# Adding expert rows into a DRAM copy of x by scattering transfers, instead of gathering them into x at the end of each layer

## The chip, the core and the metric

The kernel runs on one core of a Trainium2 chip. The metric is the device time of one execution in microseconds (us). Engines are named as in the profile: PE (TensorE matmuls), PEld (its weight loads), DVE (VectorE), ACT (ScalarE), POOL (GpSimd) and SP (SyncE). SP issues the weight loads on DMA queue q1; POOL issues the row transfers on DMA queue q0. Both queues share the core's 16 DMA engines.

## The reference, cut to what matters

Two layers over x of shape (512 tokens, 1024), float32. The first half of a layer (attention, pooling, convolution, output projection) is untouched by the change. The second half is a two-level mixture of experts:

```python
h2 = rmsnorm(x, norm2_g[l])
# each token picks one of 4 groups, then 2 of that group's 4 experts: 2 of 16 experts
for gi in range(N_GROUPS):
    a = einsum('td,edh->teh', t, w_gate[gi])      # 1024 -> 512
    b = einsum('td,edh->teh', t, w_up[gi])        # 1024 -> 512
    act = silu(a) * b * gate[:, gi, :, None]
    y = y + einsum('teh,ehd->td', act, w_down[gi])  # 512 -> 1024
x = x + y
```

After layer 2 a last rmsnorm is written out.

## The kernel before

**Experts and their rows.** Each of the 16 experts of a layer has 96 slots (`CAP`). For expert e, POOL gathers the 96 rows of h2 from DRAM by a table `tab` in three transfers (`gather`, L578); DVE transposes them (`rows_t`, L1687); PE multiplies by the gate and up weights (`expert_gu`, L797); ACT and DVE make the hidden rows (`silu` L1157, `hidden_t` L1694 and L1700); PE multiplies by the down weights (`expert_down`, L816 for experts 0 to 13, L821 for 14 and 15). PE's order is gu(0), gu(1), down(0), gu(2), down(1) and so on. The rows of slots lie four to a group of 32 partitions: partition 32c+i, group s holds quarter c of the row of slot 32s+i, so every transfer of rows moves pieces of 1 KB.

**Where the results go.** Results of experts 0 to 13 (`STORED` = 14) are copied by ACT from PSUM to `ysb` (`y_rows`, L1164) and stored by POOL in the DRAM tensor `yd` with four plain transfers of 96 KB (`store`, L586). In POOL's program `store(e - 4)` stands between the second and third gather of expert e. When all stores of a layer have landed, POOL issues eight indirect gathers from `yd`, two for each of the four tiles of 128 tokens, by the table `yidx`. Six add into x in SBUF as they land (L611, `compute_op=ALU.add`); the second ones of tiles 0 and 1 go to `late_rows` (L607), and DVE adds them (`add_late`, L1446). A token whose expert is not a stored one reads a row of zeros. Results of experts 14 and 15 stay in SBUF; PE spreads them over the tokens (`last_sums`, L841 and L842) and DVE adds them to x (`add_sum`, L1459), which starts the next norm.

**Weights.** A layer's weights come in pieces of 512 KB: 24 for the input projection (`w_in`), 8 for `w_out`, then k = 0 to 191 for the experts, twelve to an expert, in the order in which PE uses them. SP issues them in that order (`load`, L371), and each load waits until the previous user of its slot is done. Experts' pieces use 24 ring slots and, once, 16 deep ones: pieces 0 to 39 take the slots of `FIRST_SLOTS`, and a piece k from 40 on takes slot (k - 40) mod 24. Slots from 12 on share one landing semaphore by fours, so PE waits for four pieces together there. The last four pieces of a layer, 188 to 191, lie in slots 4 to 7. The next layer's first four pieces take slots 4 to 7 as well, and its fifth piece waits until the last gather into x tile 3 has landed (`yc_in`). Those first four pieces are split into a high and a low part by ACT (`hi`, L396) and DVE (`lo`, L401) at the end of the layer (`next_hi`, `next_lo`), before `add_sum` in DVE's program.

**A branch.** If an expert had over 96 tokens, an extra part would run; in this profile it does not (no load of it appears).

Of the kernel before, what the change touches and what calls it, by code (L numbers as in the profile page):

```python
# [60 lines left out]
FIRST_SLOTS = (*range(RAW + 6), *range(RING_E, FIRST), *range(RAW + 6, RING_E))  # L61
# [8 lines left out]
ZERO_ROW = STORED * CAP  # L70
# [4 lines left out]
LATE = 2  # L75
# [30 lines left out]
C_N = C_QUAD + 1  # L106
# [23 lines left out]
def trunk(nc, t, out):  # L130
    with ExitStack() as ctx:
# [31 lines left out]
        tab_over = sb("tab_over", [P, EXTRA], I32)  # L163
        tabf = sb("tabf", [P, 2 * E])
        warm = sb("warm", [P, 2 + 2 * DEPTH])
        yidx = sb("yidx", [P, 2, TOPE, TT], I32)
# [13 lines left out]
        h2d = [nc.dram_tensor(f"h2_rows{l}", (SEQ, D), F32, kind="Internal").ap() for l in range(DEPTH)]  # L180
        h2q = [rows.rearrange("t (q n) -> (t q) n", q=4) for rows in h2d]
# [30 lines left out]
        late_rows = [ar(A_L, D), ar(A_V, D)]  # L212
# [87 lines left out]
        yc_in = [sem(f"yc_in{tt}") for tt in range(TT)]  # L300
        ysum_ready, late_add = sem("ysum_ready"), sem("late_add")
# [219 lines left out]
        def _(pool):  # L521
# [30 lines left out]
            for l in range(DEPTH):  # L552
# [4 lines left out]
                if l == 0:  # L557
                    pool.wait_ge(sig_set, 2)
                    pool.wait_ge(dve_step, 1)
                    for tile in range(1 + EXTRA):  # L560
                        pool.dma_start(yd[ZERO_ROW + tile * P:ZERO_ROW + (tile + 1) * P, :], zeros).then_inc(y_zero, 16)

# [18 lines left out]
                def store(e):  # L581

                    pool.wait_ge(y_set, STORED * l + e + 1)
                    rows = yd[e * CAP:(e + 1) * CAP, :].rearrange("(s i) (c n) -> c i s n", s=SG, c=4)
                    for c in range(4):
                        pool.dma_start(rows[c], ysb[G * c:G * c + G, :].rearrange("i (s n) -> i s n", s=SG)).then_inc(y_stored, 16)  # L586

                for e in range(E):
# [3 lines left out]
                    gather(e, (SG - 1,))  # L592
                store(STORED - 2)
# [5 lines left out]
                if l == 0:  # L599
                    pool.wait_ge(y_zero, 16 * (1 + EXTRA))  # L600
# [14 lines left out]
                with pool.If(extra > 0):  # L615
                    pool.wait_ge(late_add, LATE * (l + 1))
# [10 lines left out]
                    for k in range(TOPE):  # L627
                        if k:
                            pool.wait_ge(over[l].xg_in, 16 * (EXTRA + TT))
                        for tt in range(TT):  # L630
                            pool.indirect_dma_start(x[:, tt, :], None, yd, bass.IndirectOffsetOnAxis(ap=yidx[:, 1, k, tt:tt + 1], axis=0),
# [467 lines left out]
        def _(sc):  # L1099
# [59 lines left out]
            def y_rows(l, e):  # L1159

                sc.wait_ge(w_used, down_piece(l, e) + 4)
                if l or e:
                    sc.wait_ge(y_stored, 64 * (STORED * l + e))
# [204 lines left out]
        def _(ve):  # L1368
# [74 lines left out]
            def add_late(l, tt):  # L1443

                ve.wait_ge(yc_in[tt], 32 * (l + 1))
                V.tensor_tensor(x[:, tt, :], late_rows[tt], x[:, tt, :], ALU.add).then_inc(late_add, 1)  # L1446

            def sum_ready(l, tt):

                if tt < LATE:  # L1450
                    ve.wait_ge(late_add, LATE * l + tt + 1)
                else:
                    ve.wait_ge(yc_in[tt], 32 * (l + 1))
                ve.wait_ge(ysum_ready, TT * l + tt + 1)

            def add_sum(l, tt):
# [3 lines left out]
                ve.wait_ge(x_moe, TT * l + tt + 1)  # L1460

# [154 lines left out]
            def extras(l):  # L1616
# [5 lines left out]
                V.scalar_tensor_tensor(out=R["b2"], in0=e2k[:], scalar=float(CAP), in1=p2k[:], op0=ALU.mult, op1=ALU.add)  # L1622
                V.tensor_scalar(R["c2"], e2k[:], float(STORED), None, ALU.is_lt)
                link(V.tensor_tensor_scan(R["cum"], cst[:, C_ONE:C_ONE + E], R["ex"], 0.0, ALU.mult, ALU.add))
                link(V.scalar_tensor_tensor(out=R["c2"], in0=p2k[:], scalar=float(CAP), in1=R["c2"], op0=ALU.is_lt, op1=ALU.mult))
                V.tensor_tensor(first_of[:], R["cum"], R["ex"], ALU.subtract)
                V.tensor_copy(ovx[:, EXTRA:EXTRA + 1], R["cum"][:, E - 1:E])
                link(V.scalar_tensor_tensor(out=R["c2"], in0=R["b2"], scalar=float(-ZERO_ROW), in1=R["c2"], op0=ALU.add, op1=ALU.mult))
                V.tensor_scalar(yidx[:, 0], R["c2"], float(ZERO_ROW), None, ALU.add)
# [5 lines left out]
            def over_rows(l):  # L1635
# [29 lines left out]
                V.tensor_scalar(yidx[:, 1], R["d2"], float(ZERO_ROW), None, ALU.add)  # L1665
# [66 lines left out]
            for l in range(DEPTH):  # L1732
# [43 lines left out]
                if l == 0:  # L1776
                    ve.wait_ge(y_zero, 16 * (1 + EXTRA))
# [113 lines left out]
                rows_t(l, 1)  # L1891
                last_choice()
# [17 lines left out]
                with ve.If(extra > 0):  # L1910
                    last_y(l, 1)
                    for tt in range(LATE):
# [81 lines left out]
```

## Time and profile before

| | |
|---|---|
| median of 3 runs | 1169.62 us (1167.87 to 1170.56) |
| the profiled execution | 1169.02 us, span 1167.2 us, mean granted clock 0.975 |
| busy share of the span | PE 94%, PEld 74%, DVE 46%, ACT 26%, POOL 18% |
| DMA | 284.27 MB, mean 244 GB/s |
| q1 (SP, weights) | 237.60 MB, 53.6% of 16 engines |
| q0 (POOL, rows) | 44.75 MB, 12.0% of 16 engines |

Layer 0's experts run from about 300 to 570 us, layer 1's from 879 to 1151 us. The span is the time from the first to the last recorded instruction; 1.8 us of the execution lie around it. PE's busy share is a mean over stages: within a stage one must look at what PE waits for, and at how full the DMA engines are. A DMA share of 1.00 or a little over means that all 16 engines are occupied.

### The profile page before, as it was taken

The page shows a single profiled execution, that of the slowest core. Times are in us where ns is not written, and L with a number is a line of the kernel's source. Part 1 is how long each engine was busy: PE and PEld are TensorE (multiplying, and loading weights), DVE is VectorE, ACT ScalarE, POOL GpSimd, SP SyncE. Part 2 cuts the span into 40 slices and gives each one's busy share as a digit, 9 for nine tenths or more (in the row PEclk, how much of TensorE's full clock was granted, in tenths as well). Part 3 has the DMA queues.
Part 4 walks back from the last instruction along what each step waited for, and adds up shares of the span by engine and source line. Part 5 has one row for each costly group of instructions (what it writes and reads, how often), then busy time and mean ns, then how long its engine had stood idle before and what let it go on. Part 6 is the DMA issues. An engine that isn't in the chain of part 4 may idle for free. (4 is left out here: it accounts for less than half of the span.)

```text
span 1167.2 us, 27605 instructions
## 1 busy us (share of the span) xinstructions
PE 1099.8 (94%) x12160; PEld 865.8 (74%) x12160; DVE 533.6 (46%) x1237; ACT 298.9 (26%) x572; POOL 207.4 (18%) x277
## 2 busy tenths in 40 slices
PE   8999998999899999999589999989998999999994
PEld 7866885688687978786378668847886899788952
DVE  5997997435211201110369889964352112111114
ACT  5234238522000010000242341484320000100002
POOL 4200000000332333322200000000012333233231
PEclk9999999999999999999889999999989999999997
DMA  9832211127979999999924122011299799999996
GB/s 344 266 123 86 73 36 55 49 97 296 400 267 368 403 402 403 401 406 366 296 106 126 55 87 83 30 38 55 90 345 400 267 399 403 403 402 403 405 333 173
DMA packets 87655, 284.27 MB, mean 244 GB/s; under 512 B 11888, under 2 KB 11952, under 8 KB 87520
## 3 DMA queue, kind: packets, MB, share of 16 engines
q1 hardware_dynamic: 71040, 237.60, 53.6%
q0 software_dynamic: 16480, 44.75, 12.0%
q8 instruction: 99, 1.62, 0.6%
q14 instruction: 36, 0.29, 0.1%
HBM read 259.23 MB, written 23.07 MB: 242 GB/s over the span
## 5 line engine op out<-in xcount | busy, mean ns | idle before, releaser
L1694 DVE SCALAR_TENSOR_TENSOR arena<-ps,gslot,arena 128x128 f32<-128x128 f32 x96 | 27.8, 344 | 409.2 <-ACT arena L1157 409.2
L797 PE MATMUL ps<-raw,arena 128*32 128x256 f32 x2880 | 166.8, 385 | 9.6 <-DVE arena L1687 8.8
L797 PEld LDWEIGHTS ps<-raw,arena 128*32 128x32 f32 x2880 | 133.0, 111 | 38.7 <-DVE arena L1687 9.1
L797 PE MATMUL ps<-arena 128*32 128x256 f32 x2784 | 160.6, 379 | 0.6 <-issue 0.3
L797 PEld LDWEIGHTS ps<-arena 128*32 128x32 f32 x2784 | 129.2, 110 | 27.2 <-issue 6.0
L578 POOL DMA_INDIRECT gain<-h_rows,tab x96 | 93.9, 978 | 278.4 <-DVE arena L1687 226.1
L420 PE MATMUL ps<-a_hi,w_hi 128*128 128x512 f32 (+1 forms) x304 | 121.4, 399 | 2.8 <-DVE w_lo L401 2.1
L422 PE MATMUL ps<-a_hi,w_lo 128*128 128x512 f32 (+1 forms) x304 | 118.7, 390 | 0.0
L421 PE MATMUL ps<-a_lo,w_hi 128*128 128x512 f32 (+1 forms) x304 | 118.7, 390 | 0.0
L1157 ACT ACTIVATE arena<-ps 128x384 f32<-128x384 f32 x32 | 15.7, 491 | 346.9 <-PE ps L797 346.9
L396 ACT ACTIVATE w_hi<-raw 128x1024 fp32r<-128x1024 f32 (+1 forms) x64 | 65.3, 1023 | 141.9 <-PE ps L422 130.6
L1510 DVE SCALAR_TENSOR_TENSOR arena<-arena,chan 128x512 f32<-128x512 f32 x120 | 90.0, 750 | 3.3
L401 DVE TENSOR_TENSOR w_lo<-raw,w_hi 128x1024 fp32r<-128x1024 f32 (+1 forms) x64 | 74.8, 1172 | 34.9 <-ACT w_hi L396 34.5
L586 POOL DMA_DIRECT2D y_rows<-arena x112 | 63.4, 582 | 100.8 <-ACT arena L1164 100.7
L420 PEld LDWEIGHTS ps<-a_hi,w_hi 128*128 128x128 f32 (+1 forms) x304 | 56.3, 185 | 30.2 <-issue 15.8
L420 PE MATMUL ps<-w_hi,a_hi 128*128 128x512 f32 x192 | 75.1, 391 | 0.0
L527 POOL DMA_DIRECT2D gain<-in_norm_g x2 | 1.1, 554 | 415.3 <-PE ps L959 415.3
L422 PE MATMUL ps<-w_hi,a_lo 128*128 128x512 f32 x192 | 74.7, 389 | 0.0
L421 PE MATMUL ps<-w_lo,a_hi 128*128 128x512 f32 x192 | 74.7, 389 | 0.0
L816 PE MATMUL ps<-arena,pw 128*32 128x256 f32 x1152 | 68.2, 386 | 3.4 <-DMA arena<-in_w_dn 3.4
L642 PE MATMUL ps<-cst 128*128 128x128 f32 x392 | 54.9, 301 | 15.1 <-DVE x_sb L1459 15.1
L816 PE MATMUL ps<-raw,arena 128*32 128x256 f32 x1152 | 67.3, 379 | 0.0
(235 smaller groups left out, 1506.5 us busy)
## 6 DMA issues: line engine op xcount, KB each, us to landing
raw<-in_w_gu SPq DMA_DIRECT2D x120, 512.0 KB
arena<-in_w_gu SPq DMA_DIRECT2D x116, 512.0 KB
raw<-in_w_dn SPq DMA_DIRECT2D x64, 512.0 KB
arena<-in_w_dn SPq DMA_DIRECT2D x52, 512.0 KB
raw<-in_w_in SPq DMA_DIRECT2D x40, 512.0 KB
y_rows<-arena POOLq DMA_DIRECT2D x112, 96.0 KB
deep<-in_w_gu SPq DMA_DIRECT2D x20, 512.0 KB, 12.9
raw<-in_w_out SPq DMA_DIRECT2D x16, 512.0 KB
```

What stands on the lines that cost most here:

```text
L396: nc.scalar.activation(split_slot(w_hi, k, w), at_slot(slot_of[n], w), ACT.Copy).then_inc(w_hi_set, 1)
L401: nc.vector.tensor_tensor(split_slot(w_lo, k, w), at_slot(slot_of[n], w), split_slot(w_hi, k, w).bitcast(F32), ALU.subtract).then_inc(w_lo ...
L420: nc.tensor.matmul(o, lh, rh, start=start, stop=False)
L421: nc.tensor.matmul(o, lh, rl, start=False, stop=False)
L422: return nc.tensor.matmul(o, ll, rh, start=False, stop=stop)
L578: pool.indirect_dma_start(xg[:, s * QC:(s + 1) * QC], None, h2q[l], bass.IndirectOffsetOnAxis(ap=tab[:, s, e:e + 1], axis=0)).then_inc(xg_ ...
L586: pool.dma_start(rows[c], ysb[G * c:G * c + G, :].rearrange("i (s n) -> i s n", s=SG)).then_inc(y_stored, 16)
L642: T.matmul(ps[:, bank, 3 * P:4 * P], left, right, start=True, stop=True)
L797: mm = T.matmul(o, rows, piece[:, :, c * P:(c + 1) * P], start=b == 0, stop=b == 7)
L816: mm = T.matmul(ps[G * c:G * c + G, D_BANK + s, 0:QC], act, piece[:, c // 2, c % 2 * QC:(c % 2 + 1) * QC], start=b == 0, stop=b == 3)
L1510: V.scalar_tensor_tensor(out=acc[:, m, :], in0=src, scalar=w, in1=acc[:, m, :], op0=ALU.mult, op1=ALU.add).then_inc(conv_tap, 1)
L1694: ins = V.scalar_tensor_tensor(out=slu[:, s, :], in0=hidden(e, 1)[:, s, :], scalar=gslot[:, s, e:e + 1], in1=slu[:, s, :], op0=ALU.mult, o ...
```

## The change

`store` no longer writes to `yd`: it issues three indirect transfers with `compute_op=ALU.add`, which add the 1 KB pieces of `ysb` onto rows of `xd`, a DRAM tensor that holds a copy of x and 96 spare rows behind it. POOL writes that copy (four transfers of 512 KB) after the gathers of expert 0. Empty slots go to spare rows by a table `tab_out` that DVE makes with three small instructions (`spare_rows`). The store of an expert waits for the one before it, because a token has two experts. At the end, four plain transfers bring x back, in place of the eight gathers; `add_late` goes, and so do five small instructions that made `yidx[:, 0]`. The next layer's first four pieces take slots 8 to 11, the slots of the first twelve expert pieces rotate accordingly, and the wait ahead of the fifth piece goes.

```diff
-FIRST_SLOTS = (*range(RAW + 6), *range(RING_E, FIRST), *range(RAW + 6, RING_E))
+FIRST_SLOTS = (*range(4, RAW), *range(4), *range(RAW, RAW + 6), *range(RING_E, FIRST), *range(RAW + 6, RING_E))
...
-                slot = k % RAW
+                slot = (k + 4) % RAW
...
-                        if l and g == 1 and j == 0:
-                            sp.wait_ge(yc_in[TT - 1], 32 * l)
...
                 def store(e):
+                    if e == 0:
+                        pool.wait_ge(tab_out_set, l + 1)
+                        for tt in range(TT):
+                            pool.wait_ge(x_moved[tt], 32 * l + 16)
+                        if l == 0:
+                            pool.wait_ge(y_zero, 16 * (1 + EXTRA + DEPTH))
                     pool.wait_ge(y_set, STORED * l + e + 1)
-                    rows = yd[e * CAP:(e + 1) * CAP, :].rearrange("(s i) (c n) -> c i s n", s=SG, c=4)
-                    for c in range(4):
-                        pool.dma_start(rows[c], ysb[G * c:G * c + G, :].rearrange("i (s n) -> i s n", s=SG)).then_inc(y_stored, 16)
+                    if l or e:
+                        pool.wait_ge(y_stored, 16 * SG * (STORED * l + e))
+                    for s in range(SG):
+                        pool.indirect_dma_start(xq[l], bass.IndirectOffsetOnAxis(ap=tab_out[:, s, e:e + 1], axis=0),
+                                                ysb[:, s * QC:(s + 1) * QC], None, compute_op=ALU.add).then_inc(y_stored, 16)
 
                 for e in range(E):
                     gather(e, range(SG - 1))
                     if e >= 4:
                         store(e - 4)
                     gather(e, (SG - 1,))
+                    if e == 0:
+                        for tt in range(TT):
+                            pool.dma_start(xd[l][tt * P:(tt + 1) * P, :], x[:, tt, :]).then_inc(x_moved[tt], 16)
...
-                pool.wait_ge(y_stored, 64 * STORED * (l + 1))
-                for tt, k in ((2, 0), (3, 0), (0, 0), (0, 1), (1, 0), (2, 1), (3, 1), (1, 1)):
-                    at = bass.IndirectOffsetOnAxis(ap=yidx[:, 0, k, tt:tt + 1], axis=0)
-                    if k and tt < LATE:
-                        if tt:
-                            pool.wait_ge(w_used, (l + 1) * PIECES_L - 8)
-                        pool.indirect_dma_start(late_rows[tt], None, yd, at).then_inc(yc_in[tt], 16)
-                        continue
-                    if k:
-                        pool.wait_ge(yc_in[tt], 32 * l + 16)
-                    pool.indirect_dma_start(x[:, tt, :], None, yd, at, compute_op=ALU.add).then_inc(yc_in[tt], 16)
+                pool.wait_ge(y_stored, 16 * SG * STORED * (l + 1))
+                for tt in range(TT):
+                    pool.dma_start(x[:, tt, :], xd[l][tt * P:(tt + 1) * P, :]).then_inc(x_moved[tt], 16)
...
             def sum_ready(l, tt):
-                if tt < LATE:
-                    ve.wait_ge(late_add, LATE * l + tt + 1)
-                else:
-                    ve.wait_ge(yc_in[tt], 32 * (l + 1))
+                ve.wait_ge(x_moved[tt], 32 * (l + 1))
                 ve.wait_ge(ysum_ready, TT * l + tt + 1)
...
+            def spare_rows(l):
+
+                link(V.tensor_tensor(spare[:], cst[:, C_SPARE:C_SPARE + SG].unsqueeze(2).to_broadcast([P, SG, E]), tab[:], ALU.subtract))
+                link(V.scalar_tensor_tensor(out=spare[:], in0=gslot[:], scalar=0.0, in1=spare[:], op0=ALU.is_equal, op1=ALU.mult))
+                V.tensor_tensor(tab_out[:], spare[:], tab[:], ALU.add).then_inc(tab_out_set, 1)
```

## Rows read from the trace of the kernel before

**Rows 1.** Windows: us, busy of PE, PEld, DVE, ACT, POOL, PEclk, DMA share, GB/s.

```profile
348.00:364.00 16.00, 16.00 (x302) 12.78 (x298) 2.42 (x7) 1.29 (x2) 5.53 (x8) 1.00 0.87 301
1018.00:1034.00 16.00, 16.00 (x298) 13.53 (x294) 2.42 (x7) 1.29 (x2) 5.26 (x8) 1.00 1.03 401
```

**Rows 2.** Chain that ended last: start us, us, what; two experts' down matmuls.

```profile
1046.40 5.18 PE ps L816 x96
...
1062.02 5.18 PE ps L816 x96
```

**Rows 3.** Timeline: PE's down matmuls of expert 13, after its only waits for weights.

```profile
532.66 5.39 PE L816 MATMUL ps<-arena,pw 128*32 128x256 f32 x96 [1.38 <-DMA arena<-in_w_dn]
1111.43 7.07 PE L816 MATMUL ps<-arena,pw 128*32 128x256 f32 x96 [1.98 <-DMA arena<-in_w_dn]
```

**Rows 4.** Chain that ended last, at the end of layer 1.

```profile
1118.56 0.81 ACT arena L1164
...
1121.31 6.42 DMA y_rows<-arena
...
1128.12 1.66 POOL x_sb L611
...
1140.67 11.33 DMA arena<-y_rows,yidx
...
1153.30 1.10 DVE x_sb L1459
```

**Rows 5.** Timeline of DVE, PE and ACT at the end of layer 0.

```profile
562.99 1.28 DVE L1707 TENSOR_TENSOR a_lo<-ps,a_hi 96x512 fp32r<-96x512 f32 x2 [5.58 <-ACT a_hi L1176]
569.21 0.39 PE L842 MATMUL ps<-a_lo,a_hi 96*128 96x512 f32 x1
577.75 1.23 DVE L1446 TENSOR_TENSOR x_sb<-arena,x_sb 128x1024 f32<-128x1024 f32 x1 [12.17 <-DMA arena<-y_rows,yidx]
577.98 1.06 ACT L396 ACTIVATE w_hi<-raw 128x1024 fp32r<-128x1024 f32 x1 [2.02 <-DMA raw<-in_w_in]
578.90 4.62 DVE L401 TENSOR_TENSOR w_lo<-raw,w_hi 128x1024 fp32r<-128x1024 f32 x4
583.44 2.48 DVE L1459 TENSOR_TENSOR x_sb<-ps,x_sb 128x1024 f32<-128x1024 f32 x2
```

**Rows 6.** Timeline of DVE and PE at the end of layer 1.

```profile
1144.95 1.28 DVE L1707 TENSOR_TENSOR a_lo<-ps,a_hi 96x512 fp32r<-96x512 f32 x2 [7.10 <-ACT a_hi L1176]
1146.39 0.19 PEld L842 LDWEIGHTS ps<-a_lo,a_hi 96*128 96x128 f32 x1
```

**Rows 7.** DMA queues of 1132 to 1138 us: packets, MB, share of 16 engines.

```profile
q0 software_dynamic: 313, 1.16, 101.9%
```

**Rows 8.** DMA queues of 562 to 572 us.

```profile
q0 software_dynamic: 361, 1.33, 67.1%
q1 hardware_dynamic: 361, 1.35, 37.0%
```

**Rows 9.** DMA queues of 1080 to 1096 us.

```profile
q1 hardware_dynamic: 1556, 5.67, 89.0%
q0 software_dynamic: 336, 0.79, 13.0%
```

**Rows 10.** A window before SP's load of piece 58 in layer 1, and that load.

```profile
920.00:922.00 2.00, 2.00 (x44) 1.90 (x40) 1.97 (x7) 0.00 (x0) 0.23 (x1) 1.00 0.07 27
...
928.41 6.80 SPq L371 DMA_DIRECT2D arena<-in_w_gu  x6
```

**Rows 11.** Timeline of PE and DVE at the start of layer 1's experts.

```profile
879.45 17.57 PE L797 MATMUL ps<-raw,arena 128*32 128x256 f32 x288 [4.09 <-DVE arena L1687]
886.45 0.45 DVE L1687 STREAM_TRANSPOSE arena<-gain 128x256 f32<-128x256 f32 x1 [2.12 <-DMA gain<-h_rows,tab]
```

**Rows 12.** Window after PE's wait at 1109.5 us.

```profile
1113.00:1114.00 1.00, 1.00 (x16) 0.69 (x12) 0.00 (x0) 0.00 (x0) 0.00 (x0) 0.50 1.04 414
```

**Rows 13.** The adding gathers of L611, from issue to landing.

```profile
DMA to landing us min/median/max: 7.6/9.6/16.2
```

More of the change, by code:

```diff
@@ L69 @@
 STORED = E - LAST
-ZERO_ROW = STORED * CAP
+ZERO_ROW = 0
 SUM_BANK = (2, 4, 6, 0)
@@ L74 @@
 AHEAD = 4
-LATE = 2
 SUM_FREE = ((2, 3, 4, 5, 6, 7), (0, 1))
@@ L105 @@
 C_QUAD = C_SEL + 20
-C_N = C_QUAD + 1
+C_SPARE = C_QUAD + 1
+C_N = C_SPARE + SG
 RW_COLS = 64
@@ L163, in trunk @@
         tab_over = sb("tab_over", [P, EXTRA], I32)
+        tab_out = sb("tab_out", [P, SG, E], I32)
+        spare = sb("spare", [P, SG, E])
         tabf = sb("tabf", [P, 2 * E])
         warm = sb("warm", [P, 2 + 2 * DEPTH])
-        yidx = sb("yidx", [P, 2, TOPE, TT], I32)
+        yidx = sb("yidx", [P, TOPE, TT], I32)
         e2k = sb("e2k", [P, TOPE, TT])
@@ L180, in trunk @@
         h2d = [nc.dram_tensor(f"h2_rows{l}", (SEQ, D), F32, kind="Internal").ap() for l in range(DEPTH)]
+        xd = [nc.dram_tensor(f"x_rows{l}", (SEQ + CAP, D), F32, kind="Internal").ap() for l in range(DEPTH)]
+        xq = [rows.rearrange("t (q n) -> (t q) n", q=4) for rows in xd]
         h2q = [rows.rearrange("t (q n) -> (t q) n", q=4) for rows in h2d]
@@ L299, in trunk @@
             sem(n) for n in ("lasthot_set", "put_ready", "put_set", "ylast_hi", "ylast_lo"))
-        yc_in = [sem(f"yc_in{tt}") for tt in range(TT)]
-        ysum_ready, late_add = sem("ysum_ready"), sem("late_add")
+        x_moved = [sem(f"x_moved{tt}") for tt in range(TT)]
+        ysum_ready, tab_out_set = sem("ysum_ready"), sem("tab_out_set")
         x_moe, out_done = sem("x_moe"), sem("out_done")
@@ L561, in _ @@
                         pool.dma_start(yd[ZERO_ROW + tile * P:ZERO_ROW + (tile + 1) * P, :], zeros).then_inc(y_zero, 16)
+                    for rows in xd:
+                        pool.dma_start(rows[SEQ:SEQ + CAP, :], zeros[0:CAP]).then_inc(y_zero, 16)
                 k = 2 * l + 1
@@ L630, in _ @@
                         for tt in range(TT):
-                            pool.indirect_dma_start(x[:, tt, :], None, yd, bass.IndirectOffsetOnAxis(ap=yidx[:, 1, k, tt:tt + 1], axis=0),
+                            pool.indirect_dma_start(x[:, tt, :], None, yd, bass.IndirectOffsetOnAxis(ap=yidx[:, k, tt:tt + 1], axis=0),
                                                     compute_op=ALU.add).then_inc(over[l].xg_in, 16)
@@ L1162, in y_rows @@
                 if l or e:
-                    sc.wait_ge(y_stored, 64 * (STORED * l + e))
+                    sc.wait_ge(y_stored, 16 * SG * (STORED * l + e))
                 A.copy(ysb.rearrange("p (s n) -> p s n", s=SG), ps[:, D_BANK:D_BANK + SG, 0:QC]).then_inc(y_set, 1)
@@ L1664, in over_rows @@
                 step(V.scalar_tensor_tensor(out=R["d2"], in0=R["b2"], scalar=float(OVER_ROW - ZERO_ROW - E * P), in1=R["d2"], op0=ALU.add, op1=ALU.mult))
-                V.tensor_scalar(yidx[:, 1], R["d2"], float(ZERO_ROW), None, ALU.add)
+                V.tensor_scalar(yidx[:], R["d2"], float(ZERO_ROW), None, ALU.add)
                 for k in range(TOPE):
@@ L1776, in _ @@
                 if l == 0:
-                    ve.wait_ge(y_zero, 16 * (1 + EXTRA))
+                    ve.wait_ge(y_zero, 16 * (1 + EXTRA + DEPTH))
                 for v, (h, b) in enumerate(DOTS):
@@ L1891, in _ @@
                 rows_t(l, 1)
+                spare_rows(l)
                 last_choice()
@@ L1911, in _ @@
                     last_y(l, 1)
-                    for tt in range(LATE):
-                        add_late(l, tt)
                     O = over[l]
@@ L1935, in _ @@
                     last_y(l, 1)
-                    for tt in range(LATE):
-                        add_late(l, tt)
                     next_lo()
@@ L1955, in shape_constants @@
     c[:, C_QUAD] = np.arange(P) // G
+    c[:, C_SPARE:C_SPARE + SG] = 4 * (SEQ + G * np.arange(SG) + np.arange(P)[:, None] % G) + np.arange(P)[:, None] // G
     c[:, C_TOK:C_TOK + TT] = np.arange(SEQ).reshape(TT, P).T
```

12 lines of the change are left out of this document (removed).

## The prediction

> **What bounds the kernel now.** I read the windows of the expert stages first. From about 364 us in layer 0 and 936 us in layer 1 on, PE is busy without a gap, and at the same time the DMA engines are full (share 1.03, 401 GB/s) [rows 1]. Two engines can't both be the limit for long, so the next view is which of them waits last. PE takes 15.6 to 15.7 us for an expert [rows 2]. In that time the DMA engines must bring twelve pieces (6.29 MB), one expert's gathers (0.39 MB) and its store (0.39 MB): 7.08 MB at 401 GB/s are 17.6 us. So PE eats up a lead of loaded weights, some 1.9 us for each expert, and the lead is just gone at expert 13: PE waits there for in_w_dn, 1.38 us in layer 0 and 1.98 us in layer 1, and nowhere else in these stages [rows 3]. From there on the stage's end stands where the DMA engines put it, and work added to them before that point moves the end by as much.
>
> The second thing to see is the end of a layer. In layer 1 the chain goes from the last store (6.42 us to land) through the eight gathers to an 11.33 us landing of late rows, and then to DVE's `add_sum`, L1459, at 1153.3 [rows 4]. In layer 0 the gap is wider: PE starts its last sum at 569.21, the late rows are added at 577.75, then DVE makes four low halves (4.62 us), and the first sum is added at 583.44 [rows 5].
>
> **What the ends give back.** Layer 0: without late rows, DVE is held by what stands ahead of `add_sum` in its program. Expert 15's low halves end at 564.3; four low halves of the next layer's pieces (4.62 us) then end at 569.0, if ACT's splits (1.06 us each, from about 563.5) and the pieces are there [rows 5]. The pieces are: their new slots 8 to 11 were last used by pieces 168 to 171, so they follow piece 191 directly. So `add_sum` could start at 569.1 instead of 583.44: 14.3 us. Next in line is PE, whose sums end at 569.6; tile 3 is added some 5 us after tile 0, so PE doesn't hold it. Layer 1: DVE is free at 1146.2, and the last matmul for tile 0 is loaded at 1146.39 [rows 6], so `add_sum` starts at about 1146.9 instead of 1153.2: 6.3 us. Together 20.6 us, if x is back by then. The readback is 2.1 MB or 5.3 us of full engines. In layer 1 `ysb` is ready at 1119.4; three issues of up to 1.66 us, 0.3 us apart, take 5.6 us; landing 6.4 us [rows 4]; four issues and the moving 8 to 11 us: 1140 to 1143, some 4 us early. In layer 0 expert 13's matmuls end at 538.1 [rows 3], the copy at 538.9, and the same steps lead to 559 to 563, 6 us early. A microsecond late would cost one.
>
> **What the accumulation costs.** This is the term that decides. No row shows a transfer that accumulates in DRAM; the nearest are the gathers that add into SBUF. Alone on the engines they moved 1.16 MB in 101.9% of 6 us, 5.27 us of all engines for one MB [rows 7]; beside weights 1.33 MB in 67.1% of 10 us, 5.05 us [rows 8]. Plain row transfers in pieces of 1 KB took 13.0% of 16 us for 0.79 MB, 2.63 us for one MB [rows 9]. An expert's 0.393 MB would thus cost 0.95 to 1.04 us more than its plain store; I take 1.0. The bounds: 0, if the second read finds room beside the weights, and 4.1 us, if the extra goes by rows and not by bytes (rival B). A gain is excluded: as many bytes are moved as before.
>
> How many stores count? Those between the point where SP is held and the wait at expert 13. In layer 1 SP is held at piece 58 until 928.41, and by 920 the engines run dry (share 0.07) [rows 10]; in layer 0 the window from 348 shows the end of the same gap (0.87) [rows 1]. What is added before is free: the copy of x (5.3 us a layer, 10.6 us in all without that gap of some 8 us) and the stores of experts 0 and 1. So the eleven stores of experts 2 to 12 are paid in each layer: 11 x 1.0 x 2 = 22.0 us. Expert 13's store comes after the wait, where the pieces have some us in hand.
>
> **Smaller terms.** PE will wait more, and in larger lumps, since from slot 12 on four pieces share a semaphore. After the 1.98 us wait the granted clock stood at 0.50 (1.2 GHz) [rows 12], and the same 96 matmuls took 7.07 us against 5.39 after the shorter wait [rows 3]. With a longer wait layer 0 gets that too: 1.7 us. The copy of x stands in q0 ahead of expert 1's gathers, whose last rows are transposed at 886.45 and are wanted at about 890, when PE has done 192 of its matmuls (10.5 us from 879.45) [rows 11]. 2.1 MB at half the engines take 10.5 us from about 875, so they come at 888 to 891: 0 to 1.5 us, of which I take 0.5, and 0 in layer 0, where PE starts later behind the copy. The new waits hold nobody: the store's wait for the previous store is already met, because `y_rows` waits for the same count, and `x_moved` and `tab_out` are ready an expert earlier. Behind the store on POOL is the third gather of an expert; three issues hold it at most 5.6 us longer, and its rows are needed 15 us later. The rotated first slots let piece 40 wait for piece 8 instead of 0, some 10 us later; the copy of x and the pieces still queued cover that, and otherwise it costs up to 2 us a layer. Three small DVE instructions come and five go where DVE idles, and 0.8 MB of zeros lie in layer 0's light first stage. All of these: 0.
>
> **Sum.** -14.3 - 6.3 + 22.0 + 1.7 + 0.5 = +3.6 us on the span of 1167.2: 1170.8. The profiled execution took 1.8 us more than its span, 1172.6, and the median of the runs lies 0.6 above it: 1173.2 us.
>
> **Rivals.** (A) The faster one: the accumulation's second read costs the weights little, because it is done while the engines would wait anyway. For it: q1's own cost hardly rose beside the adding gathers (2.74 us for one MB against 2.51) [rows 8, 9]. Against it: in both rows the engines are full and move fewer bytes [rows 7, 8]. At 0 us a store PE's shift and the clock term go as well: 1169.6 - 20.6 + 0.5 = 1149.5; at 0.5 us a store about 1161. It decides for faster by over 0.2% below 0.73 us a store.
>
> (B) The cost goes by rows. The adding rows of before have 4 KB, the new ones 1 KB. If the extra 2.64 us for one MB is really 1.38 us for 128 rows, a store of 3 x 128 rows pays 4.1 us, and 22 of them 91 us: 1169.6 - 20.6 + 2.2 + 91 = 1242. Against it: plain pieces of 1 KB cost hardly more for a MB than 4 KB ones, 2.63 against 2.51 [rows 9].
>
> The Trainium skill (Collectives: The Full Stack, "The bandwidth ceiling: the fold count and why AG ≠ RS ≠ AR") says that an adding transfer is slow not for the add but because it needs two source reads. By that rule the cost follows the bytes read, and the time stays at 1173 where B has 1242; whether it holds with a destination in DRAM no row of before shows.
>
> (C) The scatters' landing becomes the limit: if they take as long as the slowest adding gather (16.2 us) [rows 13], x is back about 6 us late in layer 1 and 4 us in layer 0: 1183. Against it: those gathers queued behind one another, and here three small transfers follow each other.
>
> **How the numbers follow.** Forecast 0.52, its own range 1169 to 1180 (0.8 to 1.3 us a store); A 0.28; B 0.10; C 0.10. A measurement of this kernel can tell about 0.2%, 2.3 us, from no change. Slower: 0.33 of the forecast's 0.52, with B and C 0.53. Same: 0.16 of the forecast and 0.04 of A, 0.20. Faster: 0.24 of A and 0.03 of the forecast, 0.27. The range is 1156 to 1186: it leaves out A's lower part (0.11) and B (0.09, since a milder B lies inside).
>
> **What would show it.** In the profile of the changed kernel PE waits for weights several times a layer, 11 to 13 us more than before, in the last third of each expert stage; the DMA share stays at 1.03 there while GB/s falls to about 380; L1459 follows PE's sums at once in both layers; and q0's share rises although its MB hardly do. If PE's waits for weights don't grow, A is right; if they grow by over 30 us a layer, B. The prediction is wrong as well if DVE still waits for a transfer into x ahead of `add_sum`.

## The result

The changed kernel takes 1180.32 us (median of 3 runs, 1178.72 to 1181.74) against 1169.62: ratio 1.0093, interval [1.0065, 1.0121], so it is slower by 10.7 us. The profiled execution has a span of 1178.4 us, 11.2 more than before; the mean granted clock is 0.975 in both. The forecast was 1173.2 us with a range of 1156 to 1186: the sign holds, but the sum of +3.6 us on the span is 7.6 short of the measured +11.2. In the changed kernel's code, lines up to some L800 stand 3 further down (gate and up matmuls L800, down matmuls L819, last experts L824), and some are new: the copy of x is L606, the scattering store L596, the readback L615; `add_sum` is L1454.

### What the page says

First the busy line of the page, its packet line and the two queues (packets, MB, share of 16 engines).

```profile
PE 1108.9 (94%) x12160; PEld 840.4 (71%) x12160; DVE 532.3 (45%) x1229; ACT 298.2 (25%) x572; POOL 262.8 (22%) x251
...
DMA packets 94599, 285.05 MB, mean 242 GB/s; under 512 B 11472, under 2 KB 22288, under 8 KB 94464
...
q1 hardware_dynamic: 71040, 237.60, 53.4%
q0 software_dynamic: 23424, 45.54, 14.0%
```

The packet line of the kernel before:

```profile
DMA packets 87655, 284.27 MB, mean 244 GB/s; under 512 B 11888, under 2 KB 11952, under 8 KB 87520
```

The moved bytes are nearly as before (45.54 MB in q0 against 44.75), but the packets under 2 KB went from 11952 to 22288. Without those under 512 B, that is from 64 to 10816: 10752 more. The 84 scatters of 128 pieces have just 10752 pieces of 1 KB, so each of them is a packet of its own, and q0 takes 14.0% of the engines where it took 12.0%.

### The stage of the experts

The window of 1018 to 1034 us (the columns of [rows 1]) of the changed kernel:

```profile
1018.00:1034.00 16.00, 16.00 (x298) 12.41 (x290) 2.55 (x7) 1.29 (x2) 7.69 (x6) 1.00 1.05 380
```

Against [rows 1] the engines are as full (1.05) and move 380 GB/s instead of 401. The queues of 960 to 1040 us, of the changed kernel and then of the kernel before:

```profile
q1 hardware_dynamic: 7868, 25.86, 83.1%
q0 software_dynamic: 2880, 3.93, 21.8%
```

```profile
q1 hardware_dynamic: 8833, 28.03, 89.2%
q0 software_dynamic: 1682, 3.94, 13.0%
```

While five experts pass, q0 needs 8.8% of 80 us, 7.0 us, more for as many MB. What that does to PE stands in the timeline, which has these down matmuls after waits for weights (a short one of 0.33 us at 1050.88 is left out; those of [rows 3] are the only ones of before):

```profile
470.63 5.73 PE L819 MATMUL ps<-arena,pw 128*32 128x256 f32 x96 [0.54 <-DMA arena<-in_w_dn]
509.75 8.06 PE L819 MATMUL ps<-arena,pw 128*32 128x256 f32 x96 [4.75 <-DMA arena<-in_w_dn]
546.65 6.69 PE L819 MATMUL ps<-arena,pw 128*32 128x256 f32 x96 [2.94 <-DMA arena<-in_w_dn]
...
1090.14 7.99 PE L819 MATMUL ps<-arena,pw 128*32 128x256 f32 x96 [4.24 <-DMA arena<-in_w_dn]
1129.04 7.33 PE L819 MATMUL ps<-arena,pw 128*32 128x256 f32 x96 [5.00 <-DMA arena<-in_w_dn]
```

Down(0) to down(13), first matmul to first matmul, took 207.7 us in layer 0 and 208.3 in layer 1 before (324.96 to 532.66, 903.11 to 1111.43). It takes 221.3 (from 325.36) and 222.7 (from 906.34) now: +13.6 and +14.4 us. Up to expert 8 the steps are those of before within 1.1 us in all; the rest of the growth lies in the steps to experts 9 to 13, where the waits are.

### The ends of the layers

DVE at the end of layer 0 and of layer 1, and POOL's readback, of the changed kernel.

```profile
578.27 1.28 DVE L1703 TENSOR_TENSOR a_lo<-ps,a_hi 96x512 fp32r<-96x512 f32 x2 [5.58 <-ACT a_hi L1179]
579.70 4.63 DVE L404 TENSOR_TENSOR w_lo<-raw,w_hi 128x1024 fp32r<-128x1024 f32 x4
584.25 2.48 DVE L1454 TENSOR_TENSOR x_sb<-ps,x_sb 128x1024 f32<-128x1024 f32 x2
...
1161.29 1.29 DVE L1703 TENSOR_TENSOR a_lo<-ps,a_hi 96x512 fp32r<-96x512 f32 x2 [5.58 <-ACT a_hi L1179]
1164.38 2.48 DVE L1454 TENSOR_TENSOR x_sb<-ps,x_sb 128x1024 f32<-128x1024 f32 x2 [1.80 <-PE ps L845]
...
567.37 2.23 POOL L615 DMA_DIRECT2D x_sb<-x_rows  x4 [7.21 <-DMA x_rows<-arena,tab_out]
```

The 12.17 us wait of [rows 5] is gone. The low halves of expert 15, the four low halves of the next layer's pieces and the sum follow each other without a gap in layer 0, and in layer 1 it is PE that `add_sum` waits for. x is back in time in both.

### The books

Time of the same event in us, changed kernel minus kernel before:

| event | layer 0 | layer 1 |
|---|---|---|
| gate and up matmuls of expert 0 | | +1.2 |
| down(0) | +0.4 | +3.2 |
| down(13) | +14.0 | +17.6 |
| first of the last sums (561.76 and 1142.20 before) | +15.3 | +17.9 |
| `add_sum` of tile 0 | +0.8 | +11.2 |

The ends gave back 14.5 and 6.7 us; the two stages took 13.6 and 14.4; the rest is +0.4 and +2.0 at the starts, +1.3 and +0.3 for slower matmuls after down(13), and +0.4 between the layers. That is the 11.2 us.

### The profile page after: what moved, and what is told of

It reads as the page before. It is cut to its first block and busy times, and to the rows that moved or that the text cites. A ratio compares the mean times of both kernels' runs of the same rounds, so it can differ in the third digit from the quotient of the medians.

```text
span 1178.4 us, 27600 instructions
## 1 busy us (share of the span) xinstructions
PE 1108.9 (94%) x12160; PEld 840.4 (71%) x12160; DVE 532.3 (45%) x1229; ACT 298.2 (25%) x572; POOL 262.8 (22%) x251
## 3 DMA queue, kind: packets, MB, share of 16 engines
q0 software_dynamic: 23424, 45.54, 14.0%
## 5 line engine op out<-in xcount | busy, mean ns | idle before, releaser
L800 PE MATMUL ps<-raw,arena 128*32 128x256 f32 x2880 | 167.1, 385 | 11.7 <-DVE arena L1683 10.4
L800 PE MATMUL ps<-arena 128*32 128x256 f32 x2784 | 159.9, 379 | 5.4 <-DMA arena<-in_w_gu 3.2
L596 POOL DMA_INDIRECT x_rows<-arena,tab_out x84 | 132.1, 1572 | 129.1 <-ACT arena L1167 112.0
L800 PEld LDWEIGHTS ps<-raw,arena 128*32 128x32 f32 x2880 | 121.9, 111 | 52.9 <-DVE arena L1683 11.1
L800 PEld LDWEIGHTS ps<-arena 128*32 128x32 f32 x2784 | 119.0, 110 | 42.0 <-issue 10.6
L1160 ACT ACTIVATE arena<-ps 128x384 f32<-128x384 f32 x32 | 15.7, 490 | 356.4 <-PE ps L800 356.4
L819 PE MATMUL ps<-arena,pw 128*32 128x256 f32 x1152 | 74.6, 415 | 17.8 <-DMA arena<-in_w_dn 17.8
L819 PEld LDWEIGHTS ps<-arena,pw 128*32 128x32 f32 x1152 | 48.0, 119 | 42.9 <-issue 25.6
L1683 DVE STREAM_TRANSPOSE arena<-gain 128x256 f32<-128x256 f32 x96 | 38.0, 420 | 65.8 <-DMA gain<-h_rows,tab 61.5
```

The source lines that it names most:

```text
L596: pool.indirect_dma_start(xq[l], bass.IndirectOffsetOnAxis(ap=tab_out[:, s, e:e + 1], axis=0), ysb[:, s * QC:(s + 1) * QC], None, compute_ ...
L800: mm = T.matmul(o, rows, piece[:, :, c * P:(c + 1) * P], start=b == 0, stop=b == 7)
L819: mm = T.matmul(ps[G * c:G * c + G, D_BANK + s, 0:QC], act, piece[:, c // 2, c % 2 * QC:(c % 2 + 1) * QC], start=b == 0, stop=b == 3)
L1683: V.transpose(there[:, s], xg[:, s * QC:(s + 1) * QC].rearrange("p (b i) -> p b i", b=8)).then_inc(xt_set, 1)
```

## Experiments

Each is compared with the kernel before, timed on the same chip. Where a step is read from a trace, it is that of one profiled execution.

### Plain scatter instead of the adding one

Edit of the changed kernel:

```diff
-  ysb[:, s * QC:(s + 1) * QC], None, compute_op=ALU.add).then_inc(y_stored, 16)
+  ysb[:, s * QC:(s + 1) * QC], None).then_inc(y_stored, 16)
```

> The changed kernel with the same three scattering transfers a store, but without the addition (they overwrite; so the experts' sums are left out of x, the second writer of a row wins). Theory P (the addition is what costs, because its second read and its 1 KB packets hold the DMA engines, about 1.4 us a store more than the plain one): the growth of 13.5 and 14.4 us between the down products of expert 0 and of expert 13 goes, and with it 1 to 2 us of low clock: about 1151 us, 29 us under the changed kernel, and PE waits for weights 1 to 2 us a layer as before. Rival S (scattered rows in DRAM are what costs, added or not): about 1180 us, as the changed kernel.

Measured: 1212.74 us, ratio 1.0341 [1.0303, 1.0379]. Both theories missed: it is 32 us slower than with the addition. Queues of 960 to 1040 us, then a line of the waits (us in all, times, longest), then one of the page's groups:

```profile
q1 hardware_dynamic: 8384, 27.75, 89.8%
q0 software_dynamic: 1152, 3.15, 10.1%
```

```profile
PEld ps L800 <- issue: 85.8, 153, 1.9
```

```profile
L596 POOL DMA_INDIRECT x_rows<-arena,tab_out x84 | 82.1, 977 | 116.4 <-ACT arena L1167 99.3
```

Two readings. For the transfers it answers the question: scattered by the same table but without the addition, q0 needs 10.1% of 80 us for 3.15 MB, 2.6 us for one MB, which is the plain price of [rows 9]; in the changed kernel it is 17.4 us for 3.93 MB, 4.4 us for one MB. The extra is in the addition. For the time it answers nothing, because PE is slowed by something else: an expert takes 18.3 us, no transfer is named as the cause, and PE's weight loads idle 85.8 us on "issue" where the changed kernel has 21.4. So the price had to be measured in another way.

### Adding stores without a scatter

Edit of the kernel before (the blocks of `yd` are set to zero at the start):

```diff
-  pool.dma_start(rows[c], ysb[...]).then_inc(y_stored, 16)
+  pool.dma_start(rows[c], ysb[...], accum_op=ALU.add).then_inc(y_stored, 16)
```

> Edit of the kernel before: its 14 direct stores per layer add to the destination (rows laid one behind the other, into 14 blocks of zeros that are written at the start of the program) instead of overwriting it; no scatter, the gathers and late rows stay. What it leaves wrong: layer 1 adds onto layer 0's rows, so the output is not the reference's. Theory P (the addition is the price, wherever the rows lie, and because adding rows go in packets of 1 KB): the stage of the experts grows as in the changed kernel, down(0) to down(13) by 12 to 14 us in each layer, packets under 2 KB rise by about 10,000, and the ends of the layers stay as before, so 1169.6 + 26 = 1193 to 1200 us. Rival S (the scatter by a table of rows is the price): the stage stays within 2 us of before and the time within 1169 to 1174. Rival M (half: the second read of the destination is the price, the packets stay long): 4 to 8 us a layer, 1178 to 1186.

Measured: 1211.09 us, ratio 1.0347 [1.0305, 1.0389]. Down(0) to down(13) takes 220.1 and 221.7 us, +12.4 and +13.4. The packets of 512 B to 2 KB rise by 10752, as in the changed kernel. Queues of 960 to 1040 us and PE's waits in layer 0:

```profile
q1 hardware_dynamic: 7942, 26.15, 83.8%
q0 software_dynamic: 2808, 3.81, 20.9%
```

```profile
517.39 6.89 PE L820 MATMUL ps<-arena,pw 128*32 128x256 f32 x96 [5.09 <-DMA arena<-in_w_dn]
...
553.77 7.08 PE L820 MATMUL ps<-arena,pw 128*32 128x256 f32 x96 [3.59 <-DMA arena<-in_w_dn]
```

It is the picture of the changed kernel, with no table and no scatter: P holds, S and M fall. Of the stages' growth of 13.6 and 14.4 us, 12.4 and 13.4 come with the addition alone. The total is above P's 1193 to 1200, since the zero blocks delay down(0) by 8.7 us and the two ends cost 5 and 4 us more; the ends weren't followed up.

### Half of the stores adding

The same kernel, with `accum_op` only where e is odd:

```diff
+  **(dict(accum_op=ALU.add) if e % 2 else {})
```

> The kernel before with direct adding stores (down(0) to down(13) 220.1 and 221.7 us against 207.7 and 208.3 with plain ones), but only the stores of the odd experts add, 7 of 14 in a layer; those of the even experts overwrite. The output isn't the reference's, as layer 1's odd rows add onto those of layer 0. It asks whether the price is so much a store, or what is left of it after a stock of landed weights is used up. By the windows an adding store takes 1.4 us more of the transfer engines than a plain one, 18 us for the 13 before down(13), of which 13 to 14 show: a stock worth 4 to 5 us would hide the rest. Theory K (stock first): 6 or 7 x 1.4 = 9 us less 4.5 gives 3.5 to 5.5 us more than before in each layer, 211 to 213.5 us, nearly all of it in the last three experts. Rival L (in proportion): 6 to 7 us more, 214 to 215, spread over all experts.

Measured: 1197.35 us, ratio 1.0238 [1.0205, 1.0271]. Down(0) to down(13): 213.8 and 215.1 us, +6.1 and +6.8. PE's waits in layer 0:

```profile
512.21 6.93 PE L820 MATMUL ps<-arena,pw 128*32 128x256 f32 x96 [2.99 <-DMA arena<-in_w_dn]
...
547.72 5.39 PE L820 MATMUL ps<-arena,pw 128*32 128x256 f32 x96 [2.68 <-DMA arena<-in_w_dn]
```

In size that is L, in place it is K: the growth is in proportion to the stores, and nearly all of it shows in the steps to experts 11 to 13. Both follow if the lead is just used up without any adding store, which [rows 3] said, so that I was wrong to grant it a hidden 4 to 5 us. Counted as the prediction counts, the stores of experts 2 to 12, five add here and eleven in the two other kernels:

| kernel | paid stores | growth, layer 0 and 1 | for one store |
|---|---|---|---|
| odd experts add directly | 5 | 6.1, 6.8 | 1.22, 1.36 |
| all add directly | 11 | 12.4, 13.4 | 1.13, 1.22 |
| the changed kernel | 11 | 13.6, 14.4 | 1.24, 1.31 |

The count is the prediction's and isn't measured here. The store of expert 1 stands at the edge: in the changed kernel its scatters start at 348.9 and 929.4 us, in the gap in which SP is held, and the engines are full again from about 354 and 935 us. If it counts too, the divisors are 6, 12 and 12, and a store costs 1.02 and 1.13, 1.04 and 1.12, 1.13 and 1.20 us.

### Three adding stores, eleven plain scatters

Edit of the changed kernel:

```diff
-  compute_op=ALU.add
+  **({} if 2 <= e <= 12 else dict(compute_op=ALU.add))
```

> Edit of the changed kernel: only the stores of experts 0, 1 and 13 add; those of experts 2 to 12 scatter plainly (their rows overwrite, so the output is not the reference's). It gives a dose between the changed kernel (14 adding stores, down(0) to down(13) 221.0 and 222.7 us) and the kernel with none (which lost 32 us more in TensorE's own gaps, not named by any transfer). Theory P (each adding store takes 1.3 us of the transfer engines more than a plain one): down(0) to down(13) falls by 11 to 12 us in each layer to 209 to 211, the end of the layers stays as in the changed kernel, time 1180.3 - 23 = 1155 to 1160 us, and the software queue's share at 960 to 1040 falls from 21.8% to about 15%. Rival G (plain scatters, whatever the reason, bring TensorE's gaps of 0.6 to 1.9 us at the first matmuls of an expert): the period of an expert is 18 us and the time 1195 to 1212 us though the queue's share falls.

Measured: 1199.31 us, ratio 1.025 [1.0209, 1.029]: G holds. PE's gate and up matmuls behind adding stores (first line) and behind the first plain one:

```profile
334.11 10.56 PE L800 MATMUL ps<-deep,arena 128*32 128x256 f32 x186
...
365.72 6.84 PE L800 MATMUL ps<-raw,arena 128*32 128x256 f32 x93
373.37 5.43 PE L800 MATMUL ps<-raw,arena 128*32 128x256 f32 x96 [0.80 <-issue]
```

The steps from down to down are 15.7 to 16.0 us while the stores of experts 0 and 1 add, and 18.0 to 18.5 with the plain ones (19.4 at expert 7, where the steps of the other kernels have 17 as well), in both layers, from the first plain store on. So the loss comes anew with each expert's plain scatter, some 2.5 us. The exception is the last step, to expert 13: it takes 16.9 us in both layers (16.8 in the kernel with plain scatters alone). Its scatters are the first that have no gather of a later expert behind them.

### Plain scatter and a later copy of x

Edit of the changed kernel: no `compute_op` in any store, and the copy of x one expert later:

```diff
-                    if e == 0:
+                    if e == 1:
                         for tt in range(TT):
                             pool.dma_start(xd[l][...], x[:, tt, :])
```

> Edit of the changed kernel: no store adds (as in the kernel with plain scatters, 1212.7 us), and the copy of x is queued behind expert 1's gathers. Output not the reference's, since rows overwrite each other. It asks what TensorE's gaps in that kernel are: they began at 318 to 325 us, before its first store at 336.6 us. Theory A (the gaps go with the order of the early transfers or of the instructions): the gaps go and the time is 1149 to 1156. Theory B (the gaps go with what the stores write, or with their kind): they stay and the time is 1208 to 1213.

Measured: 1209.92 us (2 runs), ratio 1.0348 [1.0299, 1.0397], steps of 17.6 to 18.9 us but for those to experts 7 (19.4 and 19.6) and 13 (16.8): B holds, the place of the copy of x has no part in it. Why PE stands still beside plain scatters stays open (last section).

### Copy of x behind expert 1's gathers

The second of these two edits alone, with adding stores as in the changed kernel.

> The changed kernel with the copy of x issued after the gathers of expert 1 instead of those of expert 0. Theory: expert 1's rows no longer queue behind 2.1 MB, so the late start of its products (3.2 us in layer 1, 1.2 to 2.9 us in layer 0) goes and the whole stage moves up by 2.0 us in layer 1 and 0.5 us in layer 0: about 1178 us, 2 to 3 us under the changed kernel. Rival: the stage's end stands where the DMA engines put it and an early stall is made up later: no change, 1180 us.

Measured: 1178.08 us (6 runs), ratio 1.0062 [1.0042, 1.0082], span 1174.7. PE's second expert, in the changed kernel and here:

```profile
880.69 12.10 PE L800 MATMUL ps<-raw,arena 128*32 128x256 f32 x192 [4.43 <-DVE arena L1683]
894.36 5.55 PE L800 MATMUL ps<-raw,arena 128*32 128x256 f32 x94 [1.57 <-DVE arena L1683]
```

```profile
879.31 17.67 PE L800 MATMUL ps<-raw,arena 128*32 128x256 f32 x286 [4.10 <-DVE arena L1683]
```

The wait of 1.57 us is gone, and down(0) of layer 1 comes 2.9 us earlier than in the changed kernel. The ratios differ by 0.3% (2.2 us between the medians, 3.6 by the ratios), and their intervals overlap a little: a gain of 2 to 4 us is likely, and would be the cost of the copy in front of the gathers. The stages still take 220.8 and 222.3 us.

### Slots and wait alone

The kernel before with only this part of the change:

```diff
-FIRST_SLOTS = (*range(RAW + 6), ...
+FIRST_SLOTS = (*range(4, RAW), *range(4), ...
-                slot = k % RAW
+                slot = (k + 4) % RAW
-                        if l and g == 1 and j == 0:
-                            sp.wait_ge(yc_in[TT - 1], 32 * l)
```

> The kernel before with one part of the change alone: the next layer's first four pieces in slots 8 to 11, the first expert pieces rotated, and no wait ahead of the fifth piece. Theory: the late rows set the start of add_sum in layer 0, not the pieces (both stood near 578 us), and the earlier pieces now share the engines with the gathers, so nothing is gained: 1168 to 1173 us. Rival: the pieces were half of the gap at the end of layer 0: 5 us or more less, 1164 us.

Measured: 1173.02 us, ratio 1.0031 [1.0014, 1.0049]. This part by itself gains nothing and costs some 2 to 4 us; the stages take 208.6 us in both layers (+0.9 and +0.3). In layer 0 the late rows are added at 582.23 instead of 577.75 and `add_sum` starts at 587.91 instead of 583.44, since the gathers now share the engines with the next layer's pieces. In the changed kernel there are no such gathers.

### Plain gathers instead of the copy: three steps to a faster kernel

The ends are worth 21 us to the changed kernel; the question is whether they are to be had with the cheap stores. On top of the last edit, all eight gathers go plainly into eight buffers, and DVE adds them; three tiles are added before the low halves of expert 15:

```diff
-  pool.indirect_dma_start(x[:, tt, :], None, yd, at, compute_op=ALU.add)
...
+  pool.indirect_dma_start(late_rows[q], None, yd, bass.IndirectOffsetOnAxis(...))
```

> The kernel before with plain stores as they were, slots as in the changed kernel, and at the layer's end eight plain gathers into eight free buffers, added by DVE (eight additions of 1.2 us), instead of six adding gathers and two late ones. Theory: nothing is added to the DMA engines before expert 13, and plain gathers take 11 us of them in place of 19, so both ends are given back nearly whole (12 of 14.3 us in layer 0, 4.6 of 6.3 us in layer 1): about 1153 us. Rival: the gathers and the next pieces together still keep the engines full until after PE's sums, and DVE's additions come late: 1160 us or more.

Measured: 1167.95 us, ratio 0.998 [0.9958, 1.0002]: nearly nothing. DVE at the end of layer 0, then PE:

```profile
569.59 2.48 DVE L1443 TENSOR_TENSOR x_sb<-arena,x_sb 128x1024 f32<-128x1024 f32 x2 [2.62 <-DMA arena<-y_rows,yidx]
574.61 1.28 DVE L1701 TENSOR_TENSOR a_lo<-ps,a_hi 96x512 fp32r<-96x512 f32 x2 [2.54 <-issue]
...
575.35 0.79 PE L835 MATMUL ps<-a_hi 96*128 96x512 f32 x1 [10.60 <-DVE a_lo L1701]
```

DVE works in order: the third tile's rows came late, and expert 15's low halves stood behind them. The gathers shared the engines with the next layer's pieces: from 549 to 565 us q1 held 59.3% of them and q0 42.6%. So two tiles before the low halves, the others behind the splits, and the fifth piece held again:

```diff
-EARLY = 3
+EARLY = 2
+                        if l and g == 1 and j == 0:
+                            sp.wait_ge(yc_in[TT - 1], 32 * l)
...
                     last_y(l, 1)
+                    next_lo()
                     for tt in range(EARLY, TT):
                         add_late(l, tt)
-                    next_lo()
```

> An attempt at a faster kernel: the kernel before with its cheap plain stores, all eight row gathers plain into eight buffers and added by VectorE; two of the four token tiles are added ahead of the last expert's low halves, two behind the four splits for the next layer, and the next layer's fifth weight piece waits until the gathers have landed, so that these don't share the engines with it. It computes what the reference does. Theory: the gathers land within 12 us of the last store's landing (by 561 and 1138 us), VectorE is never late for the last expert, and the first sum of layer 0 starts at 572 to 575 instead of 583.4, that of layer 1 at 1150 instead of 1153: 1169.6 - 9 - 3 = 1157 us, range 1154 to 1163. Rival (holding back the weights costs at the start of layer 1 what it saves, since the pieces behind the fourth come 8 us later): first sum early but the matmuls of the next layer wait for the weights, 1165 to 1170 us.

Measured: 1162.98 us (10 runs), ratio 0.9948 [0.9928, 0.9968]. `add_sum` of layer 0 comes 47.4 us after down(13) instead of 50.8, that of layer 1 37.8 instead of 41.7. The theory asked for more in layer 0, where the first adds began at 560.43, a little late, for the first four pieces were still ahead of the gathers. These were held too, `next_lo` went behind the adds again, and `EARLY` became 3 in layer 1:

```diff
-                        if l and g == 1 and j == 0:
+                        if l and g == 0 and j == 0:
                             sp.wait_ge(yc_in[TT - 1], 32 * l)
```

> The faster kernel (plain stores, eight plain gathers, VectorE adds, 1163.0 us) with two edits: none of the next layer's weight pieces is sent before the eight gathers have landed (until now the first four were sent ahead of them, and the gathers issued at 549.0 us let VectorE begin only at 560.4), and the two late tiles are added before the four splits instead of behind them; in layer 1 three tiles instead of two are added ahead of the last expert's low halves. It computes what the reference does. Theory: 8 gathers of 0.5 MB take 10 to 11 us when they have the transfer engines to themselves, so they land by 561, VectorE adds two tiles in its idle time of 5.6 us before the low halves at 563, and the first sum comes at 573 to 575 instead of 580.4; layer 1 gains another 2 to 2.5 us: 1163.0 - 6 - 2 = 1155 us, range 1151 to 1159. Rival (what was left of the last expert's weights, not the next layer's pieces, kept the gathers back): the adds still start at 560, TensorE waits 5 us for the low halves, and the time is 1160 to 1164.

Measured: 1159.51 us (6 runs), ratio 0.9921 [0.9896, 0.9945], the lowest median of this study. Its interval overlaps with that of the step before, and its profiled execution (1164.98 us) is the slowest of the six, so that the last step's own gain isn't clear. DVE at the end of layer 0:

```profile
559.64 1.28 DVE L1703 TENSOR_TENSOR a_lo<-ps,a_hi 96x512 fp32r<-96x512 f32 x2 [5.63 <-issue]
560.85 4.87 DVE L1445 TENSOR_TENSOR x_sb<-arena,x_sb 128x1024 f32<-128x1024 f32 x4
568.53 1.28 DVE L1703 TENSOR_TENSOR a_lo<-ps,a_hi 96x512 fp32r<-96x512 f32 x2 [2.82 <-issue]
569.74 4.87 DVE L1445 TENSOR_TENSOR x_sb<-arena,x_sb 128x1024 f32<-128x1024 f32 x4
574.52 4.62 DVE L401 TENSOR_TENSOR w_lo<-raw,w_hi 128x1024 fp32r<-128x1024 f32 x4
579.06 2.48 DVE L1455 TENSOR_TENSOR x_sb<-ps,x_sb 128x1024 f32<-128x1024 f32 x2
```

The gathers are no longer late; now DVE is the limit, with 9.7 us of adds. `add_sum` stands 43.4 us after down(13), 7.4 less than before. In layer 1 it is 39.7, worse than the 37.8 of the step before: there PE's down matmuls of expert 13 took 7.07 us against 5.39 after their wait (mean granted clock 0.66 from 1110 to 1115 us, against 1.00), and the three tiles ahead of the low halves were one too many: with them and the branch behind them the halves start at 1145.54, though ACT's part was done at 1141.9. Two there weren't tried together with the held pieces.

## Why the prediction was right, and where it was short

**The frame held.** PE waits for weights at the end of each expert stage, and work on the engines before that moves the stage's end: [rows 1 to 3] said so, and the run with half of the adding stores shows half of the growth in the last steps.

**The size of the accumulation term was the step that failed.** The prediction summed 11 stores at 1.0 us in two layers, 22.0 us; the stages grew by 28.0. These 6.0 us are four fifths of what was missing, and three things have a share in them.

The price: the 1.0 us came from gathers that add into SBUF in pieces of 4 KB [rows 7, 8]. Direct adding stores, with nothing else changed in the stage, took 1.13 and 1.22 us each by the prediction's count. A count that doesn't hang on that comes from the queues of 960 to 1040 us: q0 moved as much as before (3.93 MB against 3.94) with five adding stores in it, and q1 moved 2.17 MB less, which at its former 2.55 us for one MB is 5.5 us, 1.1 us a store. As time that q0 occupies the engines the price looks higher: q0's 17.4 us in 80 for 3.93 MB, less half of the MB at the plain price of 2.64 us, leave 6.2 us for one MB of adding stores, where [rows 7, 8] have 5.05 and 5.27; that is 1.4 us a store more than plain. Not all of it is taken from the weights, for q0's share rose by 8.8 points and q1's fell by 6.1.

The rotated first slots were put at 0 in the stages. Four kernels here have them with plain stores (slots alone, and the three with plain gathers): their stages take 208.0 to 208.6 and 208.6 to 209.7 us, against 207.7 and 208.3 before, so 0.3 to 0.9 and 0.3 to 1.3 us more (each from one profiled execution). With the 12.4 and 13.4 of the direct adding stores that makes 12.7 to 13.3 and 13.7 to 14.7, and the changed kernel has 13.6 and 14.4: little or nothing is left for the scattering as such.

The count: eleven stores and not fourteen fits all three kernels, but so does twelve, with the store of expert 1. No run tells the two apart.

**Why an adding store costs what it does** stays open in part. Adding pieces of 1 KB stay packets of 1 KB, but that the shorter packets make the difference to [rows 7, 8] isn't shown, for no run here adds in pieces of 4 KB into DRAM. The Trainium skill (Collectives: The Full Stack, "The bandwidth ceiling: the fold count and why AG ≠ RS ≠ AR") says of collectives that a step with an add is slower because the add reads two sources where a copy reads one, and moves about half as much. By q0's time an adding store costs 2.4 times a plain one (6.2 against 2.64 us for one MB), so the trace agrees nearly, though the two differ in their packets as well.

**Rivals A and B.** Rival B's price by rows (4.1 us a store) is far off, as is A's of up to 0.5. One argument against B had no weight, though: it said that plain pieces of 1 KB cost hardly more than those of 4 KB. In the kernel before they don't travel as packets of 1 KB. Only 64 packets of the whole kernel have 512 B to 2 KB, and those of q0 in [rows 9] have 2.35 KB in the mean (336 for 0.79 MB).

**The ends were right.** 14.3 and 6.3 us were forecast, 14.5 and 6.7 came, from the very rows named: the splits behind the low halves in layer 0, PE's last matmul for tile 0 in layer 1.

**The gathers behind the copy of x** were put at 0.5 us for both layers; the starts of the stages cost 0.4 and 2.0. In layer 1 the gathered rows were transposed at 891.96 to 893.66 us, against the 888 to 891 of the estimate. q0 had somewhat less of the engines than the half that was assumed (44.7% from 876 to 892 us), and the 2.0 us lie above even the upper end of the 0 to 1.5.

**The clock term was right** (1.7 forecast, 1.3 and 0.3 measured), though PE had more slow groups: after waits of 4.24 to 5.00 us the 96 matmuls took 7.3 to 8.1 us. Those ahead of down(13) cost nothing, since the weights of expert 13 were later still.

**C and the signs.** C (a late scatter) didn't occur: the last scatters landed 7.2 and 7.4 us behind the last issue and x was back in time. The named waits for weights grew by 8.2 and 9.4 us a layer, less than the 11 to 13 forecast; the page puts part of the lost time to "issue" or to slow matmuls, and the distance from down to down is the better measure. The other signs came as written: waits in the last third of the stages, full engines at 380 GB/s, and `add_sum` right behind what stands ahead of it.

**Luck.** The forecast's own range, for 0.8 to 1.3 us a store, was 1169 to 1180, and 1180.3 lies at its edge. The measured time lies well inside 1156 to 1186 only because that range had been widened for rivals that didn't occur.

## What to carry to other kernels

When the DMA engines are full, a transfer is priced by the engine time it takes and not by its bytes: an accumulating transfer of 1 KB pieces took 2.4 times a plain one of the same size. Before work is moved from the end of a stage into a stage, ask which engine has a lead there and how much of it is left; here nothing was. The late gathers added as they landed, and other loads ran beside them. Plain gathers, added by DVE and with the engines nearly to themselves, got a part of the gain (9 of 21 us at the ends) at hardly any price in the stage; how much of it is due to either wasn't measured apart.

## What the runs showed of the hardware

- **Plain scatters slow PE.** Indirect stores of 1 KB pieces from SBUF to DRAM without addition need little of the DMA engines (2.6 us for one MB) and less of POOL (978 ns an instruction against 1572 with addition), yet each expert's three cost PE some 2.5 us within the gate and up matmuls. The weight loads idle there on "issue", longest behind the third scatter and the gather after it (1.28 us before 414.41); the gaps that this leaves between matmuls are mostly 0.3 to 0.8 us. The same rows stored directly or with addition don't do it. The cause is open: the place of the copy of x was ruled out, nothing else was tried. Two things point beyond the scatter alone. The loss is about 1 us instead of 2.5 where no gather stands behind the scatters (step to expert 13). And the kernel with three adding stores has a gap of 0.80 us at 325.18, before its first store, behind three plain gathers in a row (320.9 to 324.3 us).
- **Adding transfers keep their pieces apart**, directly addressed as well as scattered. The packet lines of the kernel with direct adding stores and of the one with plain scatters:

```profile
DMA packets 96391, 289.77 MB, mean 239 GB/s; under 512 B 12112, under 2 KB 22928, under 8 KB 96256
```

```profile
DMA packets 86535, 285.05 MB, mean 235 GB/s; under 512 B 11472, under 2 KB 11536, under 8 KB 86400
```

  Of 512 B to 2 KB the first has 10816, as the changed kernel has; the second has 64, as the kernel before has, though its pieces are of 1 KB too.

- **The branch in DVE's program** isn't free: between the last add ahead of it and the first instruction behind it lie 2.3 to 2.8 us of idling put to "issue" (2.82 in the last rows above, 2.54 in those of the first plain gathers). Work placed right before a branch is followed by that gap; in the kernel before, it lay in idle time.
- **The clock after a wait** isn't settled by the wait's length alone: the 96 matmuls of expert 13 took 7.07 us after 1.98 us of waiting [rows 3], but 5.39 after 2.62 us in the first kernel with held pieces, and 7.07 after 2.77 us in the second. The mean granted clock from 1110 to 1115 us was 1.00 in the first of these two and 0.66 in the second.
